# Stick-breaking values with the value tiles stationary and the weights moving, two heads side by side, and the result turned back

## The chip, the cores and the metric

The kernel runs on one core of one Trainium2 chip. The metric is the device time of one execution in microseconds. Where a profile is read, times are microseconds from the start of the profiled span. TensorE is PE in the rows (PEld is its weight load), VectorE is DVE, ScalarE is ACT, SyncE's queue is SPq.

## The reference

One step of a two-layer streaming trunk on 1024 prompt frames and 8 running streams of 16 frames with 2048 cached frames each. Each layer projects, runs two attention branches, and merges. The change touches the second branch (stick-breaking, 8 heads of 64) for the prompt only:

```python
def sb_attn_block(q, k, v, q_pos, k_pos):
    z = jnp.einsum('bqhd,bkhd->bhqk', q, k).astype(jnp.float32) * (HEAD_DIM ** -0.5)
    mask = k_pos[None, :] < q_pos[:, None]
    log_fail = jnp.where(mask, jax.nn.log_sigmoid(-z), 0.0)
    after = lax.cumsum(log_fail, axis=3, reverse=True) - log_fail
    a = jnp.where(mask, jnp.exp(jax.nn.log_sigmoid(z) + after), 0.0)
    return jnp.einsum('bhqk,bkhd->bqhd', a.astype(v.dtype), v)
```

The other branch (differential attention, 4 heads with values of 128) and the attention of the running streams over their caches ("samples") stay as they are.

## The kernel before, in words

Each layer has three phases: projection, attention, merge. The attention phase is a loop over `h`, four passes per layer, eight in all. A pass treats one head of the differential branch and two heads of the stick-breaking branch (columns `h*128-128` and on), and the caches of two streams in each branch.

All engines of a pass follow one list, `attention_steps()`. It has 16 items `n`: 0 to 7 are the query blocks of the differential branch, 8 to 15 those of the stick-breaking branch (query block `qb = n % 8`, so `qb + 1` key blocks). In the stage of item `n` the list has: `weights n` (VectorE; for n >= 8 two survival scans, L993, each with a product, L994), `scores` and `functions` of item n+1 (TensorE L774 and L776; ScalarE sigmoids L902, L903), the four transposes of one piece of cached keys (`key_t`, with L718 on TensorE), a chunk step of the samples (`c_chunk`, VectorE, L1014 to L1024), `values n-1` and `out n-1`, then the transposes of item n's weights (`prob_t`) merged with the samples' own rounds (`c_prob_t`, `c_values`, L821, which uses four strips of 32 columns), then `c_scores` (L759). Whichever engine meets a step of its own takes it in this order; nothing overtakes.

A *round* is one turn of the transposer: TensorE writes up to four transposed blocks to bank `r % 2` of `tr` (L718), and ScalarE (even `r`, L880) or VectorE (odd `r`, L948) copies them out. `r` counts up along the list, 132 rounds in a pass:

```python
    COPIER = [r % 2 for r in range(ROUNDS)]
...
                    def bank_free(r):

                        copied_one(pe, h, r - 2)
```

So a round starts when the round two before it is copied, and the copier of that one is the copier of this one.

`values n` waits for the copies of its weight rounds and for `o_ready` of the item before, then multiplies: stationary is the turned weight block (128 x 128), moving are the 64 value columns of a head; the result lies in `ov` with frames on partitions. `out n` (L1004, VectorE) copies it to `o_st`, and SP stores it (L669). A float32 matmul is two instructions, each with its weight load.

Of the kernel before, what the change touches and what calls it, by code (L numbers as in the profile page):

```python
# [15 lines left out]
P = 128  # L16
# [7 lines left out]
NP_T = SEQ // P  # L24
# [373 lines left out]
ITEMS = 2 * NP_T  # L398
# [6 lines left out]
def attention_steps():  # L405

    steps, r = [], 0  # L410

    def add(*step):
        steps.append(step)

    def rounds(kind, *what):
        nonlocal r
        add(kind, *what, r)
        r += 1

    def merged(*lists):  # L420


        total = max(len(x) for x in lists)
        for k in range(total):
            for x in lists:
                for call in x[k * len(x) // total:(k + 1) * len(x) // total]:
                    call[0](*call[1:])

    def slice_in(a):
        return [(rounds, "slice_t", a, which, half) for which in range(2) for half in range(2)]  # L430

    def sample_probs(i):
        return [(rounds, "c_prob_t", i, j) for j in range(KT // 4, -1, -1)]

    def sample_values(i):
        return [(add, "c_values", i, s) for s in range(NPIECE)]

    def scores(n, m):
        add("scores", n, m)
        if n < NP_T:  # L440
            add("max", n, m)

    def values(n):
        add("values", n)
        add("out", n)

    def chunk(i, ch):
        add("c_scores", i, ch)
        add("c_functions", i, ch)

    merged(slice_in(0))
    for m in range(2):
        scores(0, m)
        add("functions", 0, m)
    scan_next = []
    for n in range(ITEMS):
        i, q = n // 4, n % 4
        s = NPIECE - 1 - q
        keys = [(rounds, "key_t", i, s, c) for c in range(NC)]
        if q == 0:  # L460

            keys.insert(1, (rounds, "new_key_t", i))
        if n == NP_T - 1:
            merged(slice_in(1))
        work = [(add, "weights", n)]
        if n + 1 < ITEMS:
            work += [(scores, n + 1, 0), (add, "functions", n + 1, 0), (scores, n + 1, 1), (add, "functions", n + 1, 1)]
        work += [(add,) + step for step in scan_next]
        if q == 1 and 1 <= i <= 2:
            work.append((add, "c_max", i - 1))  # L470
        if n:
            work.append((values, n - 1))
        merged(keys, work)
        if q == 0:
            add("c_queries", i)
            chunk(i, NEW)
        if q == 1 and 1 <= i <= 2:
            add("c_exp", i - 1)
        probs = [(rounds, "prob_t", n, u, j) for u in range(1 if n < NP_T else 2) for j in range((n % NP_T + 4) // 4)]
        if i and q == 2:  # L480
            merged(sample_probs(i - 1), probs)
        elif i and q == 3:
            merged(sample_values(i - 1), probs)
            add("c_out", i - 1)
        else:
            merged(probs)
        scan_next = []
        if q == 0:
            scan_next.append(("c_chunk", i, NEW))
        chunk(i, s)  # L490
        scan_next.append(("c_chunk", i, s))
    for step in scan_next:
        add(*step)
    merged(sample_probs(CITEMS - 1), [(values, ITEMS - 1)])
    merged(sample_values(CITEMS - 1))
    add("c_out", CITEMS - 1)
    return steps, r


def phase_attention(nc, l, dram, const):  # L500
    scope, sbuf, psum = open_scope(nc)
# [8 lines left out]
    with scope:  # L510
# [14 lines left out]
        wt = sbuf("B_wt", [P, 2, SEQ])  # L525
        stats = [sbuf(f"B_stats{p}", [P, 8]) for p in range(2)]
        o_st = sbuf("B_o_st", [P, 4, P])

        k_in = [sbuf(f"B_k{s}", [P, PIECE, BLK]) for s in range(4)]
        v_in = [sbuf(f"B_v{s}", [P, PIECE, BLK]) for s in range(4)]  # L530
# [27 lines left out]
        new_key = {s[1]: s[-1] for s in STEPS if s[0] == "new_key_t"}  # L558
        last_key = {s[1:3]: s[-1] for s in STEPS if s[0] == "key_t"}
        last_slice = {s[1]: s[-1] for s in STEPS if s[0] == "slice_t"}  # L560
        last_prob = {s[1]: s[-1] for s in STEPS if s[0] == "prob_t"}
        last_cprob = {s[1]: s[-1] for s in STEPS if s[0] == "c_prob_t"}
        SBC = 2 * CHUNKS
# [35 lines left out]
        with nc.Block() as block:  # L599

            @block.sync
            def _(sp):
# [30 lines left out]
                def body(h, last):  # L633
                    for step in STEPS:
# [28 lines left out]
                        elif kind == "out":  # L663
# [1 line left out]
                            dst = dram["o_da" if n < NP_T else "o_sb"]  # L665
                            qb = n % NP_T
                            cols = bass.ds(h * P - P, P)
                            sp.wait_ge(S["o_ready"], h * ITEMS + (n + 1))
                            sp.dma_start(dst[qb * P:(qb + 1) * P, cols], o_st[:, n % 4, :]).then_inc(S[f"ost{n % 4}"], 16)  # L669
                            if n == NP_T - 1 and not last:  # L670

                                sp.wait_ge(S["pv_done"], h * ITEMS + NP_T)
                                load_slice(h + 1, nat_v[0], dram["v_da"][l], v_nat_sems[0])
                        elif kind == "c_out":
                            i = step[1]
                            row = bass.ds((h * 2 - 2 + i % 2) * DEC_SEQ + SEQ, DEC_SEQ)
                            sp.wait_ge(S["c_o_ready"], h * CITEMS + (i + 1))
                            for c in (1, 2, 3, 0):
                                sp.dma_start(dram["o_da" if i < 2 else "o_sb"][row, c * P:(c + 1) * P],
                                             co_st[c * DEC_SEQ:(c + 1) * DEC_SEQ, i % 2, :]).then_inc(S[f"cost{i % 2}"], 16)  # L680
# [19 lines left out]
            def _(pe):  # L700
# [8 lines left out]
                with pe.Fori(1, NC + 1) as h:  # L709
# [12 lines left out]
                    for step in STEPS:  # L722
# [61 lines left out]
                        elif kind == "values":  # L784
# [4 lines left out]
                            pe.wait_ge(S["o_ready"], h * ITEMS + n)  # L789
                            if qb == 0:  # L790
                                pe.wait_ge(v_nat_sems[a], h * 16 + 16)
                            for u in range(a + 1):
                                cols = slice(0, P) if a == 0 else slice(u * HD, (u + 1) * HD)
                                for j in range(qb + 1):
                                    last = nc.tensor.matmul(ov[:, cols], wt[:, u, j * P:(j + 1) * P], nat_v[a][:, j, cols],  # L795
                                                            start=(j == 0), stop=(j == qb))
                            last.then_inc(S["pv_done"], 1)
                        elif kind == "c_prob_t":
                            _, i, j, r = step
                            if j == KT // 4:  # L800
# [34 lines left out]
            def copy_round(eng, copy, h, step):  # L835
# [23 lines left out]
                elif kind == "prob_t":  # L859
# [2 lines left out]
                    turned(eng, h, r)  # L862
                    w = (min(4 * j + 4, n % NP_T + 1) - 4 * j) * P
                    copy(wt[:, u, 4 * j * P:4 * j * P + w], tr[:, r % 2, 0:w])
                elif kind == "c_prob_t":
                    _, i, j, r = step
                    eng.wait_ge(S["c_pv"], h * CITEMS + i)
# [58 lines left out]
            def _(dve):  # L926
# [16 lines left out]
                with dve.Fori(1, NC + 1) as h:  # L943
# [8 lines left out]
                    for step in STEPS:  # L952
# [43 lines left out]
                        elif kind == "out":  # L996
                            n = step[1]
                            dve.wait_ge(S["pv_done"], h * ITEMS + (n + 1))

                            dve.wait_ge(S[f"ost{n % 4}"], h * (4 * ITEMS) + 16 * (n // 4))  # L1000
                            if n < NP_T:
                                ins = nc.vector.tensor_scalar(o_st[:, n % 4, :], ov[:, 0:P], stats[n % 2][:, 4:5], None, ALU.mult)
                            else:
                                ins = nc.vector.tensor_copy(o_st[:, n % 4, :], ov[:, 0:P])  # L1004
                            ins.then_inc(S["o_ready"], 1)
                        elif kind == "c_chunk" and step[1] >= 2:
                            _, i, ch = step
# [484 lines left out]
```

## Time and profile before

| | us |
|---|---|
| median of 3 runs | 3612.14 |
| lowest, highest | 3611.72, 3617.63 |
| span of the profiled execution (first to last instruction) | 3607.5 |
| TensorE busy in the span | 3153.7 |
| mean granted TensorE clock, of full speed | 0.923 |

The profiled execution is given by its span; its own device time is not listed apart from the runs, whose median lies 4.6 us above the span. Busy times count overlapping matmuls once. In a row of the order of time the first number is the start, the second the length from the first start to the last modelled end of the merged instructions, `xN` their count, and the bracket the idle time of the engine before them with what ended it.

### The profile page before, as it was taken

Reading aid. Unit: us, or ns where it says so; the run is one execution under the profiler, and the core shown is the slowest. Engines: PE = TensorE matmul, PEld = TensorE weight load, DVE = VectorE, ACT = ScalarE, POOL = GpSimd, SP = SyncE. Lnnn points to the kernel's source line nnn. Section 1 sums busy time; section 2 is a strip of 40 time slices with the busy share of each in tenths; the row PEclk is TensorE's granted clock in tenths of the full one; section 3 lists DMA queues with packets and bytes.
Section 4 is the critical chain, followed back from the end, with each engine's and each line's share of the span. In section 5 each row is a group of like instructions: output and inputs, shape, how many; then the busy total and the mean of one; then the engine's idle time right before and its main releaser. Section 6 shows DMA issues by size and latency. Waiting matters only on the chain. (4 is left out here: it accounts for less than half of the span.)

```text
span 3607.5 us, 52841 instructions
## 1 busy us (share of the span) xinstructions
PE 3153.7 (87%) x19664; PEld 2367.0 (66%) x19664; DVE 1565.5 (43%) x2399; ACT 1003.8 (28%) x1751; POOL 0.2 (0%) x4
## 2 busy tenths in 40 slices
PE   6999999788888888869889999988888888886896
PEld 4888888455565555658678888875555555555685
DVE  4522200454564555655263121005645547355643
ACT  3001111343433434321030011114424344342211
POOL 0000000000000000000000000000000000000000
PEclk9999999888988889979989999999889899898898
DMA  4322221655554554354242222117455544552534
GB/s 170 137 96 93 81 87 47 219 197 175 166 170 147 195 181 145 122 194 140 94 147 100 94 93 96 73 69 242 166 176 179 198 162 150 177 180 92 191 129 162
DMA packets 288645, 516.62 MB, mean 143 GB/s; under 512 B 19040, under 2 KB 89824, under 8 KB 282208
## 3 DMA queue, kind: packets, MB, share of 16 engines
q1 hardware_dynamic: 288432, 513.72, 41.2%
q8 instruction: 140, 2.29, 0.3%
q14 instruction: 73, 0.60, 0.1%
HBM read 433.43 MB, written 84.93 MB: 144 GB/s over the span
## 5 line engine op out<-in xcount | busy, mean ns | idle before, releaser
L185 PE MATMUL A_acc<-A_w_hi,A_ht_hi 128*128 128x512 f32 x1728 | 676.2, 391 | 5.9 <-DVE A_w_lo L326 5.9
L185 PE MATMUL A_acc<-A_w_hi,A_ht_lo 128*128 128x512 f32 x1728 | 674.5, 390 | 0.0
L185 PE MATMUL A_acc<-A_w_lo,A_ht_hi 128*128 128x512 f32 x1728 | 674.3, 390 | 0.0
L185 PEld LDWEIGHTS A_acc<-A_w_hi,A_ht_hi 128*128 128x128 f32 x1728 | 325.7, 189 | 73.9 <-issue 6.6
L718 PE MATMUL B_tr<-ident,B_k 128*128 128x128 f32 x2048 | 335.8, 301 | 43.4 <-DVE B_ckt L948 27.3
L185 PEld LDWEIGHTS A_acc<-A_w_hi,A_ht_lo 128*128 128x128 f32 x1728 | 325.6, 188 | 68.2
L185 PEld LDWEIGHTS A_acc<-A_w_lo,A_ht_hi 128*128 128x128 f32 x1728 | 325.9, 189 | 67.3
L774 PE MATMUL B_sc<-B_kt,B_qt 64*128 64x512 f32 (+3 forms) x768 | 343.2, 556 | 7.7 <-DVE B_kt L948 7.7
L718 PEld LDWEIGHTS B_tr<-ident,B_k 128*128 128x128 f32 x2048 | 240.7, 152 | 162.4 <-issue 59.5
L948 DVE COPY B_ckt<-B_tr 128x512 f32<-128x512 f32 x272 | 186.8, 687 | 138.7 <-PE B_tr L718 138.1
L795 PE MATMUL B_ov<-B_nat_v,B_wt 128*128 128x64 f32 (+1 forms) x1728 | 231.1, 290 | 0.0
L718 PE MATMUL B_tr<-ident,B_ew 128*128 128x128 f32 x864 | 152.6, 297 | 83.6 <-DVE B_ckt L948 60.7
L795 PEld LDWEIGHTS B_ov<-B_nat_v,B_wt 128*128 128x128 f32 x1728 | 224.6, 209 | 0.0
L231 ACT ACTIVATE A_w_hi<-A_w_raw 128x2048 fp32r<-128x2048 f32 x48 | 89.4, 1908 | 467.4 <-PE A_acc L185 462.6
L774 PEld LDWEIGHTS B_sc<-B_kt,B_qt 64*128 64x128 f32 x768 | 133.0, 201 | 125.4 <-issue 123.6
L326 DVE TENSOR_TENSOR A_w_lo<-A_w_raw,A_w_hi 128x2048 fp32r<-128x2048 f32 x48 | 107.9, 2288 | 195.0 <-ACT A_w_hi L231 194.9
L373 DVE COPY A_stage<-A_acc 128x512 f32<-128x512 f32 x72 | 49.7, 691 | 295.6 <-PE A_acc L185 265.9
L759 PE MATMUL B_csc<-B_ckt,B_qzc 128*32 128x512 f32 x1024 | 157.8, 691 | 20.6 <-DVE B_co_st L1045 12.7
L718 PEld LDWEIGHTS B_tr<-ident,B_ew 128*128 128x128 f32 x864 | 98.6, 148 | 116.3 <-issue 59.3
L993 DVE TENSOR_TENSOR_SCAN B_surv<-B_fun 128x255 f32<-128x255 f32 (+7 forms) x128 | 172.3, 1346 | 0.0
L967 DVE TENSOR_REDUCE B_stats<-B_sc 128x1 f32<-128x256 f32 (+7 forms) x128 | 97.0, 758 | 159.4 <-PE B_sc L776 159.4
L880 ACT ACTIVATE B_ckt<-B_tr 128x512 f32<-128x512 f32 x240 | 143.6, 598 | 71.4 <-PE B_tr L718 70.8
(140 smaller groups left out, 3611.5 us busy)
## 6 DMA issues: line engine op xcount, KB each, us to landing
B_k<-in_cache_da_k SPq DMA_DIRECT2D x64, 1024.0 KB, 5.3
B_v<-in_cache_da_v SPq DMA_DIRECT2D x64, 1024.0 KB, 9.6
B_k<-in_cache_sb_k SPq DMA_DIRECT2D x64, 1024.0 KB, 5.3
B_v<-in_cache_sb_v SPq DMA_DIRECT2D x64, 1024.0 KB, 9.6
A_w_raw<-in_w_in SPq DMA_DIRECT2D x48, 1024.0 KB, 5.5
tmp_gates<-A_stage SPq DMA_DIRECT2D x72, 256.0 KB, 2.0
D_gate<-tmp_gates SPq DMA_DIRECT2D x72, 256.0 KB, 3.8
D_w_raw<-in_w_merge SPq DMA_DIRECT2D x32, 512.0 KB, 6.0
```

What stands on the lines that cost most here:

```text
L185: last = nc.tensor.matmul(acc[:, i % RING, :], h[:, k, t * P:(t + 1) * P], w[:, b, k, :], start=(n == 0), stop=(n == 3 * KC - 1))
L231: nc.scalar.activation(w_hi[:, blk_buf(blk), half * HALF:(half + 1) * HALF, :], w_raw[:, half, :].rearrange("p (k c) -> p k c", k=HALF), A ...
L326: nc.vector.tensor_tensor(w_lo[:, b, half * HALF:(half + 1) * HALF, :], w_raw[:, half, :].rearrange("p (k c) -> p k c", k=HALF), w_hi[:, b ...
L373: nc.vector.tensor_copy(stage[:, i % RING, :], acc[:, i % RING, :]).then_inc(S["psum_free"], 1)
L718: last = nc.tensor.transpose(tr[:, r % 2, j * P:(j + 1) * P], block_, ident[:, :])
L759: last = nc.tensor.matmul(csc[32 * c:32 * c + 32, 0:w], qzc[:, c, :], keys[:, c, :], start=True, stop=not masked)
L774: nc.tensor.matmul(sc[:, m, c:e], qkt[0][m * HD:(m + 1) * HD, qb * P:(qb + 1) * P], qkt[1][m * HD:(m + 1) * HD, c:e], start=True, stop=(e ...
L795: last = nc.tensor.matmul(ov[:, cols], wt[:, u, j * P:(j + 1) * P], nat_v[a][:, j, cols], start=(j == 0), stop=(j == qb))
L880: nc.scalar.activation(dst, src, ACT.Copy, scale=1.0 if scale is None else scale).then_inc(S["f_a"], 1)
L948: nc.vector.tensor_copy(dst, src).then_inc(S["f_v"], 1)
L967: nc.vector.tensor_reduce(out=stats[n % 2][:, m:m + 1], in_=sc[:, m, 0:(n + 1) * P], axis=AX.X, op=ALU.min)\
L993: step_(nc.vector.tensor_tensor_scan(out_, in_, in_, 1.0, ALU.mult, ALU.bypass))
```

## The change

For items 8 to 15 the operands of the value product change places. Stationary is now the value tile of one head (128 keys x 64), moving the turned weight block of that head (128 columns). The two heads write the two halves of the partitions of `ov` (columns 0 to 63 and 64 to 127 of the array). The result lies with head dimensions on partitions. VectorE copies it to the new buffer `o_sbt`, and a new round `o_t` turns it back one item later, behind the next item's values; the last item's is turned at once. The copier of that round writes `o_st`, and SP stores from there.

```diff
@@ def values(n):
         add("values", n)
         add("out", n)
+        if n > NP_T:
+            rounds("o_t", n - 1)
@@ end of attention_steps
     merged(sample_probs(CITEMS - 1), [(values, ITEMS - 1)])
+    rounds("o_t", ITEMS - 1)
     merged(sample_values(CITEMS - 1))
@@ SP
+                            if n < NP_T:
+                                sp.wait_ge(S["o_ready"], h * ITEMS + (n + 1))
+                                sp.dma_start(dst[qb * P:(qb + 1) * P, cols], o_st[:, n % 4, :]).then_inc(S[f"ost{n % 4}"], 16)
...
+                        elif kind == "o_t":
+                            n = step[1]
+                            copied_one(sp, h, step[-1])
+                            sp.dma_start(dram["o_sb"][(n - NP_T) * P:(n - NP_T + 1) * P, bass.ds(h * P - P, P)], o_st[:, n % 4, :])\
+                                .then_inc(S[f"ost{n % 4}"], 16)
@@ TensorE
-                            for u in range(a + 1):
-                                cols = slice(0, P) if a == 0 else slice(u * HD, (u + 1) * HD)
-                                for j in range(qb + 1):
-                                    last = nc.tensor.matmul(ov[:, cols], wt[:, u, j * P:(j + 1) * P], nat_v[a][:, j, cols],
+                            for j in range(qb + 1):
+                                if a == 0:
+                                    last = nc.tensor.matmul(ov[:, 0:P], wt[:, 0, j * P:(j + 1) * P], nat_v[0][:, j, :],
                                                             start=(j == 0), stop=(j == qb))
+                                else:
+
+                                    for u in range(2):
+                                        d = slice(u * HD, (u + 1) * HD)
+                                        last = nc.tensor.matmul(ov[d, 0:P], nat_v[1][:, j, d], wt[:, u, j * P:(j + 1) * P],
+                                                                start=(j == 0), stop=(j == qb))
                             last.then_inc(S["pv_done"], 1)
+                        elif kind == "o_t":
+                            n = step[1]
+                            pe.wait_ge(S["o_ready"], h * ITEMS + (n + 1))
+                            bank_free(r)
+                            transpose_round(r, [o_sbt[:, n % 2, :]])
@@ copy_round, either copier
+                elif kind == "o_t":
+                    n = step[1]
+                    eng.wait_ge(S[f"ost{n % 4}"], h * (4 * ITEMS) + 16 * (n // 4))
+                    turned(eng, h, r)
+                    copy(o_st[:, n % 4, :], tr[:, r % 2, 0:P])
@@ VectorE, out
+                                if n >= NP_T + 2:
+                                    turned(dve, h, turn_out[n - 2])
+                                ins = nc.vector.tensor_copy(o_sbt[:, n % 2, :], ov[:, 0:P])
```

A pass now has 140 rounds. The new ones have the numbers 76, 88, 96, 105, 114, 128, 138 and 139; a round that stood at number r before now stands at r plus the count of new ones ahead of it.

## Rows read from the trace of the kernel before

**Rows 1.** The page, busy time of each engine, share of the span, instructions.
```profile
PE 3153.7 (87%) x19664; PEld 2367.0 (66%) x19664; DVE 1565.5 (43%) x2399; ACT 1003.8 (28%) x1751; POOL 0.2 (0%) x4
```

**Rows 2.** TensorE's waits in total: for whom, us, times, longest.
```profile
PE B_tr L718 <- DVE B_ckt L948: 88.7, 82, 4.6
...
PE B_csc L759 <- DVE B_qzc L962: 19.6, 24, 0.9
```

**Rows 3.** Groups by shape, TensorE, the stick-breaking values.
```profile
L795 PE MATMUL B_ov<-B_nat_v,B_wt 128*128 128x64 f32 x1152 | 155.8, 297 | 0.0
```

**Rows 4.** Order of time, TensorE, third pass, items 9 and 10.
```profile
1211.58 0.66 PE L718 MATMUL B_tr<-ident,B_ew 128*128 128x128 f32 x2 [4.56 <-DVE B_ckt L948]
...
1222.35 1.81 PE L795 MATMUL B_ov<-B_nat_v,B_wt 128*128 128x64 f32 x8
```

**Rows 5.** Order of time, third pass, end of item 11.
```profile
1234.50 1.45 PE L795 MATMUL B_ov<-B_nat_v,B_wt 128*128 128x64 f32 x12
...
1234.99 0.61 ACT L880 ACTIVATE B_ckt<-B_tr 128x512 f32<-128x512 f32 x1
...
1235.88 1.95 PE L821 MATMUL B_csc<-B_v,B_pt 128*32 128x128 f32 x64
...
1237.76 0.66 PE L718 MATMUL B_tr<-ident,B_ew 128*128 128x128 f32 x4
...
1242.07 1.07 PE L759 MATMUL B_csc<-B_ckt,B_qzc 128*32 128x512 f32 x8 [0.47 <-DVE B_co_st L1045]
```

**Rows 6.** Order of time, third pass, item 13.
```profile
1261.30 0.06 DVE L1014 MEMSET B_csurv<- 128x1 f32 x1
...
1261.84 1.06 PE L718 MATMUL B_tr<-ident,B_k 128*128 128x128 f32 x8
...
1262.74 2.34 PE L795 MATMUL B_ov<-B_nat_v,B_wt 128*128 128x64 f32 x20
...
1264.20 0.69 DVE L948 COPY B_ckt<-B_tr 128x512 f32<-128x512 f32 x1
...
1264.92 0.83 PE L718 MATMUL B_tr<-ident,B_ew 128*128 128x128 f32 x6
...
1267.02 1.06 PE L759 MATMUL B_csc<-B_ckt,B_qzc 128*32 128x512 f32 x8
```

**Rows 7.** Order of time, third pass, values 13 and what follows.
```profile
1274.82 2.79 PE L795 MATMUL B_ov<-B_nat_v,B_wt 128*128 128x64 f32 x24
...
1276.38 0.68 DVE L948 COPY B_ckt<-B_tr 128x512 f32<-128x512 f32 x1
...
1277.44 0.27 PE L809 MATMUL B_tr<-ident,B_probs 128*16 128x128 f32 x1
```

**Rows 8.** Order of time, third pass, item 15.
```profile
1284.91 0.61 ACT L880 ACTIVATE B_ckt<-B_tr 128x512 f32<-128x512 f32 x1
1285.03 2.28 DVE L993 TENSOR_TENSOR_SCAN B_surv<-B_fun 128x1023 f32<-128x1023 f32 x1
...
1291.94 0.68 DVE L948 COPY B_ckt<-B_tr 128x512 f32<-128x512 f32 x1
...
1292.77 0.63 PE L718 MATMUL B_tr<-ident,B_ew 128*128 128x128 f32 x4 [2.43 <-DVE B_ckt L948]
...
1294.74 0.28 DVE L1004 COPY B_o_st<-B_ov 128x128 f32<-128x128 f32 x1
```

**Rows 9.** Stretches: start:end length, busy of PE, PEld, DVE, ACT, POOL, clock, DMA share, GB/s.
```profile
1211.58:1226.00 14.42, 14.42 (x49) 8.44 (x49) 7.71 (x13) 7.45 (x13) 0.00 (x0) 0.50 0.16 51
1064.85:1073.10 8.25, 7.70 (x122) 5.51 (x123) 4.10 (x8) 1.19 (x2) 0.00 (x0) 0.79 0.57 179
1292.77:1299.46 6.69, 6.13 (x122) 4.46 (x123) 4.10 (x8) 1.19 (x2) 0.00 (x0) 1.00 0.46 112
```

**Rows 10.** Order of time, TensorE, last values block, fourth and second pass.
```profile
1525.46 4.30 PE L795 MATMUL B_ov<-B_nat_v,B_wt 128*128 128x64 f32 x32
...
1081.27 6.93 PE L795 MATMUL B_ov<-B_nat_v,B_wt 128*128 128x64 f32 x32
```

More of the change, by code:

```diff
@@ L527, in phase_attention @@
         o_st = sbuf("B_o_st", [P, 4, P])
+        o_sbt = sbuf("B_o_sbt", [P, 2, P])
         k_in = [sbuf(f"B_k{s}", [P, PIECE, BLK]) for s in range(4)]
@@ L560, in phase_attention @@
         last_slice = {s[1]: s[-1] for s in STEPS if s[0] == "slice_t"}
+        turn_out = {s[1]: s[-1] for s in STEPS if s[0] == "o_t"}
         last_prob = {s[1]: s[-1] for s in STEPS if s[0] == "prob_t"}
@@ L667, in body @@
                             cols = bass.ds(h * P - P, P)
-                            sp.wait_ge(S["o_ready"], h * ITEMS + (n + 1))
-                            sp.dma_start(dst[qb * P:(qb + 1) * P, cols], o_st[:, n % 4, :]).then_inc(S[f"ost{n % 4}"], 16)
+                            if n < NP_T:
+                                sp.wait_ge(S["o_ready"], h * ITEMS + (n + 1))
+                                sp.dma_start(dst[qb * P:(qb + 1) * P, cols], o_st[:, n % 4, :]).then_inc(S[f"ost{n % 4}"], 16)
                             if n == NP_T - 1 and not last:
@@ L998, in _ @@
                             dve.wait_ge(S["pv_done"], h * ITEMS + (n + 1))
-                            dve.wait_ge(S[f"ost{n % 4}"], h * (4 * ITEMS) + 16 * (n // 4))
                             if n < NP_T:
+                                dve.wait_ge(S[f"ost{n % 4}"], h * (4 * ITEMS) + 16 * (n // 4))
                                 ins = nc.vector.tensor_scalar(o_st[:, n % 4, :], ov[:, 0:P], stats[n % 2][:, 4:5], None, ALU.mult)
                             else:
-                                ins = nc.vector.tensor_copy(o_st[:, n % 4, :], ov[:, 0:P])
+                                if n >= NP_T + 2:
+                                    turned(dve, h, turn_out[n - 2])
+                                ins = nc.vector.tensor_copy(o_sbt[:, n % 2, :], ov[:, 0:P])
                             ins.then_inc(S["o_ready"], 1)
```

## The prediction

> **What bounds the kernel now.** I read the page first: TensorE is busy 87% of the span, VectorE 43% [rows 1]. That average says "anything taken from TensorE is won", and it is to be distrusted: the change touches only the second half of each of eight passes (four head pairs in two layers). There the second view, TensorE's waits, shows 88.7 us spent waiting for VectorE to free a transpose bank, with waits up to 4.6 us, and 19.6 us for VectorE's small query copy [rows 2]. So the third view is the order of time, wait by wait, of one pass (the third; the other seven repeat its intervals to some 0.01 us except where the clock differs). In it I look at each values block for what released the TensorE instruction behind it.
>
> **Price of a values block.** Today one block of keys costs 4 instructions (two heads, each matmul in two instructions); the whole branch has 8 x 36 x 4 = 1152 [rows 3]. At the full clock 20 of them take 2.18 us to the next start and 24 take 2.62 us [rows 6, 7]: 0.109 us each, with 64 columns moving. After the change 128 move. The nearest rows with 128 moving columns are the sample branch's, which puts four 32-column strips side by side: 64 instructions in 1.88 us, 0.0294 each, so 0.118 for a set of four [rows 5]. If strips of 64 overlap as these do, a set is two instructions, 0.059 each. Bounds: 0.029 (the row itself) below, 0.118 (no overlap) above; I take 0.059, since the strips of the row overlap. Gross saving 1152 x (0.109 - 0.059) = 57.6 us at the full clock.
>
> **Price of a turn.** 64 transposes. Eight of them take 0.9 us to the values block behind [rows 6], 0.11 us each, and an edge between array shapes costs something: 12 x 0.109 = 1.31, the sample block starts at 1.38, so 0.07 us [rows 5]. I take 0.15 us; bounds 0.11 and 0.3. The Trainium skill, TensorEngine Tiling (Array Packing), Key Properties, says that a change of tiling mode drains TensorE. A turn stands between two tiled blocks, so by that rule it adds two drains; estimated as a matmul's 0.29 us less its 0.11 us spacing, 0.18 us, that would be 64 x 2 x 0.18 = 23 us if none were hidden. The row shows 0.07 us for such an edge; I keep to the row.
>
> The turn is late by one item (o_t of n-1 stands behind the values of n), so it does not wait for the copy of its own block; only the last of a pass does. The copy out of the first bank costs VectorE what it costs today (0.28 us). The second copy, 64 in all, falls to ScalarE six times in eight and to VectorE twice. SP's store moves from VectorE's copy to the turned one; nothing on TensorE's path waits for it, I cost it at nothing, and the loads queued behind it have tens of microseconds.
>
> **What really decides: the round numbers.** Copiers alternate by round number: even ScalarE, odd VectorE, and a round's bank is free when the round two before is copied. Each o_t takes a number, so from item to item the copiers of the key and weight rounds are swapped, then swapped back. Item by item, against the third pass, cumulative:
>
> Item 9 (values 8): TensorE idles 4.56 us behind VectorE's copy [rows 4]. All of the saving vanishes. 0.
>
> Item 10: the clock is at half; 8 instructions take 1.6 us to the next start (1.81 to the last one's end [rows 4]), afterwards 8 x 0.118 = 0.94, a turn 0.21: -0.45.
>
> Item 11: values 1.38 becomes 0.71, but the turn needs the bank that held key round 86, now copied by ScalarE after its sigmoids. That copy starts at 1234.99 and lasts 0.61 [rows 5], and the block would be over before it: the turn waits some 0.45. With 0.15 for itself the item adds -0.05: cumulative -0.5.
>
> Item 12: TensorE waits 0.92 us for VectorE's query copy, which comes from VectorE's own chain (the longest of the 19.6 us [rows 2]). The saving of 0.8 us is absorbed. -0.5.
>
> Item 13: VectorE has the first and third of the four key rounds (101, 103) where it has the second and fourth today, so the third's copy stands ahead of the two chunk steps. These start at 1261.30 today and last 2.9 us, to 1264.20 [rows 6]. The third key round is turned at about 1262.3 (half of the eight from 1261.84), copied by 1263.05: the chunk steps start 1.75 us later and end at 1265.95. Then come the value copy and the turned copy (105, VectorE's): 1266.4. Only then is the bank free for weight round 107, which today follows straight on the one at 1264.92. Its 2 blocks, the next 4, VectorE's copy (0.4) and the last 2 end at 1267.75 instead of 1267.02 [rows 6]: +0.73. The 1.0 us saved in the block is gone, and the cumulative shift is +0.2.
>
> Item 14: parity is as today. TensorE finishes the block 1.2 us earlier, but the second round behind it needs key round 113, copied by VectorE from 1276.38 to 1277.06 [rows 7]; TensorE can start at 1277.12 instead of 1277.44: -0.3. The four pairs of rounds behind run slightly better with the bigger copies on ScalarE: -0.15. Cumulative -0.25.
>
> Item 15, the main term. VectorE has two survival scans and two products, 1285.03 to 1291.94, without a gap; then it copies the third key round, and TensorE, idle for 2.43 us, starts the first weight round at 1292.77 [rows 8]. In the new numbering the third key round is 126 (ScalarE) and the fourth 127 (VectorE), and VectorE reaches 127 only after the chunk's scan and product: 1292.54 to 1294.74, 2.2 us [rows 8]. Weight round 129 needs that bank. VectorE also takes the second key round instead of the first ahead of the scans; ScalarE copies it today from 1284.91 for 0.61 us, and the scan begins at 1285.03 [rows 8]: 0.45 us later. So the first weight round starts 2.2 + 0.45 = 2.65 us later: cumulative +2.4. Nothing behind it gives this back: samples, c_out, the last chunk of scores and its scan follow one another.
>
> Clock. TensorE's idle grows from 2.43 us to about 6.4 (1.4 us of block saved, 2.65 later). After 4.56 us idle the granted clock was 0.50 for 14.4 us; after 2.43 us it stayed at 1.00 in the third pass, while the second pass had 0.76 there and needed 8.25 us for what takes the third 6.69 [rows 9]: 1.6 us. TensorE is busy for 6.13 of these 6.69 us [rows 9], so half clock all through would add at most 6.1. I take 2.5, nearer to the row; bounds 0 and 6.1.
>
> Tail. The last block, 32 instructions, takes 4.2 us with the clock rising in it, and 6.86 at half clock throughout [rows 10]; these two kinds are four passes each. Afterwards about 3.0 or 3.8. But here stand two turns, and the second waits for VectorE's copy of a block just finished: 0.2 latency, 0.5 wait (as c_out's 0.47), two turns of 0.15 to 0.2: about 1.1 in all (the 0.47 is in [rows 5]). And in a slow pass the sample block starts earlier at half clock. -0.15 and -1.1; mean -0.6. Bounds -2 and +0.6.
>
> Sum per pass: 2.4 + 2.5 - 0.6 = +4.3 us; eight passes: +34 us. Against the profiled span, 3607.5 + 34 = 3641.5; the median of the runs is 4.6 us above that span, so 3646.
>
> **Rivals.** (a) *TensorE sets the pace after all*, the other side: VectorE reaches round 127 in time and the blocks' saving arrives at the end: 57.6 - 64 x 0.22 - 8 x 0.7 = 38 us, 3574. It decides from the point where the bank of weight round 129 is free before the samples' first piece is over, at about 1288.7; today the neighbouring copy starts 1291.94 [rows 8], behind 6.9 us of scans. For it: 87% busy. Against: the idle before the weight round stands in all eight passes. (b) *The shift without the clock*: idle of 6 us doesn't cost speed. 8 x (2.4 - 0.6) = +14, 3627. Against it is [rows 9]. (c) *The halves don't overlap*: 0.118 us per instruction. Items 11, 12, 15 absorb it, items 10, 13, 14 lose some 0.6 together, the tail 2: 8 x (4.3 + 2.6) = +55, 3667. Against it is the sample branch's rate. (d) *Balance*: small earlier starts in the first half of the branch, where the half clock lasts 14.4 us in six passes and some 4 to 6 us less in two, cancel the late one: 3612, within 0.2% (7 us, about what a measurement of this kernel can tell from no change).
>
> **Numbers.** Main 0.57 (3625 to 3665), (a) 0.12, (b) 0.14, (c) 0.08, (d) 0.09. Main, (b) and (c) are slower: 0.79; faster 0.12, same 0.09. Phases of the clock are drawn anew in each pass (3 us in item 10, 5 in the tail), some 8 us over all. The range 3604 to 3672 leaves out (a) and the far ends.
>
> **What would show it.** L795 instructions 64 wide, two in 0.12 us. Item 15's first weight round starts behind a key copy by VectorE that follows the chunk product, with 6 us idle before it, at the same wait in all passes; granted clock there near 0.5. In item 13 a wait of some 1.8 us before the second weight round. TensorE's busy time down, its idle up by more. I am wrong if VectorE's key copy does not follow the chunk product, if the clock holds over 6 us, or if a wait on ScalarE after its sigmoids is larger than 0.45 us.

## The result, and the profile after

The median of the changed kernel is 3630.93 us (6 runs, 3627.92 to 3640.37), that of the kernel before, run beside it, 3611.15 us. The ratio is 1.0068, 95% interval 1.0045 to 1.0092: slower by 0.7%, some 25 us. One execution of experiment 5 (6004.71 us) and one of the kernel before beside it (7628.07 us) were slow ones, which the ratios leave out and the medians hold. The profiled execution has a span of 3626.1 us against 3607.5. The page of the changed kernel, busy times:

```profile
PE 3120.0 (86%) x19728; PEld 2292.3 (63%) x19728; DVE 1578.1 (44%) x2431; ACT 1009.1 (28%) x1783; POOL 0.2 (0%) x4
```

TensorE is busy for 33.7 us less than in [rows 1], and the span is 18.6 us longer: its idle grew by 52 us. The waits of TensorE in the changed kernel (for whom, us, times, longest; VectorE's and ScalarE's round copies are now at L974 and L906) say where:

```profile
PE B_tr L729 <- DVE B_ckt L974: 110.2, 68, 5.8
...
PE B_csc L770 <- DVE B_qzc L988: 23.5, 24, 1.5
...
PE B_tr L729 <- DVE B_o_st L974: 13.2, 8, 1.7
```

Against [rows 2], the wait for VectorE's key copies grew from 88.7 to 110.2 us in fewer and longer pieces (5.8 us instead of 4.6), the wait for its query copy from 19.6 to 23.5, and one is new: 13.2 us in 8 pieces, one in each pass, for VectorE's copy of a turned block. The groups by shape of the changed kernel, TensorE:

```profile
L811 PE MATMUL B_ov<-B_wt,B_nat_v 128*64 128x128 f32 x1152 | 84.4, 296 | 0.0
...
L729 PE MATMUL B_tr<-ident,B_o_sbt 128*128 128x128 f32 x64 | 21.3, 333 | 4.4 <-ACT B_ckt L906 2.6 <-DVE B_o_sbt L1032 1.8
```

The first row answers to [rows 3]. The mean of one is 296 ns against 297, since a row's length runs to the modelled end, which covers the overlap of pipelined matmuls; what changed is the distance of the starts, and it must be read in the order of time. The third pass again, items 11, 13 and 14 (start, length, instructions):

```profile
1232.36 0.88 PE L811 MATMUL B_ov<-B_wt,B_nat_v 128*64 128x128 f32 x12
1233.42 0.33 PE L729 MATMUL B_tr<-ident,B_o_sbt 128*128 128x128 f32 x1 [0.18 <-ACT B_ckt L906]
...
1261.05 1.31 PE L811 MATMUL B_ov<-B_wt,B_nat_v 128*64 128x128 f32 x20
...
1262.29 0.33 PE L729 MATMUL B_tr<-ident,B_o_sbt 128*128 128x128 f32 x1
...
1262.53 0.65 PE L729 MATMUL B_tr<-ident,B_ew 128*128 128x128 f32 x4
...
1264.27 0.28 DVE L1032 COPY B_o_sbt<-B_ov 128x128 f32<-128x128 f32 x1
1264.47 0.28 DVE L974 COPY B_o_st<-B_tr 128x128 f32<-128x128 f32 x1
...
1264.80 1.55 PE L729 MATMUL B_tr<-ident,B_ew 128*128 128x128 f32 x8 [1.62 <-DVE B_o_st L974]
...
1274.94 1.53 PE L811 MATMUL B_ov<-B_wt,B_nat_v 128*64 128x128 f32 x24
...
1276.86 0.27 PE L830 MATMUL B_tr<-ident,B_probs 128*16 128x128 f32 x1
...
1285.22 1.10 PE L729 MATMUL B_tr<-ident,B_k 128*128 128x128 f32 x8 [0.75 <-ACT B_ckt L906]
```

Twelve instructions of the block and the wait behind it take 1.06 us where [rows 5] had 1.38. In item 13 twenty take 1.24 us where [rows 6] had 2.18: 0.062 us each. Then the turn, then the first weight round at 1262.53; VectorE copies the block at 1264.27 and the turned block at 1264.47, and only then, after 1.62 us of idle, come the other three rounds. In item 14 the sample round stands 1.92 us behind the block's start, 2.62 in [rows 7]; at its end (1285.22) the third key round waits 0.75 us for ScalarE. Item 15:

```profile
1285.12 2.28 DVE L1019 TENSOR_TENSOR_SCAN B_surv<-B_fun 128x1023 f32<-128x1023 f32 x1
...
1286.25 1.75 PE L811 MATMUL B_ov<-B_wt,B_nat_v 128*64 128x128 f32 x28
...
1287.93 0.33 PE L729 MATMUL B_tr<-ident,B_o_sbt 128*128 128x128 f32 x1
...
1288.19 1.08 PE L842 MATMUL B_csc<-B_v,B_pt 128*32 128x128 f32 x32
...
1292.03 0.15 DVE L1046 COPY B_csurv<-B_csurv 128x1 f32<-128x1 f32 x1
...
1293.63 0.69 DVE L1052 TENSOR_TENSOR B_probs<-B_csurv,B_csig 128x512 f32<-128x512 f32 x1
1294.24 0.68 DVE L974 COPY B_ckt<-B_tr 128x512 f32<-128x512 f32 x1
...
1295.07 1.09 PE L729 MATMUL B_tr<-ident,B_ew 128*128 128x128 f32 x4 [5.80 <-DVE B_ckt L974]
```

The block ends early, TensorE is through with the first sample piece at 1289.3, and idles until 1295.07. VectorE has its scans and products until 1292.03, the chunk's scan and product (1293.63) and then, at 1294.24, the key copy that frees the bank: the order that the list gives, one step later than in [rows 8]. The tail of the third pass:

```profile
1312.31 2.62 PE L811 MATMUL B_ov<-B_wt,B_nat_v 128*64 128x128 f32 x32
...
1314.86 0.33 PE L729 MATMUL B_tr<-ident,B_o_sbt 128*128 128x128 f32 x1
...
1315.42 0.33 PE L729 MATMUL B_tr<-ident,B_o_sbt 128*128 128x128 f32 x1 [0.23 <-DVE B_o_sbt L1032]
1315.72 3.70 PE L842 MATMUL B_csc<-B_v,B_pt 128*32 128x128 f32 x128
```

32 instructions in 2.55 us, the late turn, 0.23 us of idle for VectorE's copy, the second turn, the samples: 3.41 us from the block to the samples, where the block alone takes 4.30 or 6.93 in [rows 10]. The last view, stretches of the changed kernel (length, busy of PE, PEld, DVE, ACT, POOL, clock, DMA share, GB/s):

```profile
1264.80:1271.10 6.30, 6.21 (x24) 2.47 (x24) 5.10 (x5) 2.17 (x4) 0.00 (x0) 0.73 0.19 67
1295.07:1297.95 2.88, 2.88 (x36) 2.07 (x37) 0.74 (x2) 0.00 (x0) 0.00 (x0) 0.50 0.01 5
1295.07:1304.01 8.94, 8.38 (x122) 6.04 (x123) 2.06 (x6) 1.19 (x2) 0.00 (x0) 0.72 0.54 185
```

From the first weight round of item 15 to the next scores the clock is 0.72 on the mean, 0.50 until the second weight round, and the stretch takes 8.94 us; the same work takes 6.69 at 1.00 in [rows 9]. Behind the new wait of item 13 it is 0.73. In the tail, from 1314.86 to 1319.35, it is 1.00.

To add it up, the mean of the eight passes, worked out from the starts in the order of time (us):

| from, to | before | changed |
|---|---|---|
| second half's first transpose to values 8 | 29.92 | 30.01 |
| values 8 to second weight round of item 9 | 5.34 | 5.26 |
| to values 9 | 10.01 | 10.54 |
| to values 10 | 11.82 | 11.59 |
| to values 11 | 14.80 | 14.86 |
| to values 12 | 13.44 | 13.49 |
| to values 13 | 12.08 | 13.65 |
| to values 14 | 11.28 | 11.35 |
| to first weight round of item 15 | 6.67 | 8.81 |
| to the scores behind it | 6.89 | 8.88 |
| to values 15 | 7.71 | 8.31 |
| to the end of the samples | 11.16 | 7.85 |
| sum | 141.12 | 144.60 |

3.5 us per pass, 28 us in eight. The rest of the span, in which nothing was changed, is 9.2 us shorter, 1.2 per pass. Most of it, 8.4 us, lies in the six places where one pass follows another in the same layer: from the last pair sum of a pass to the first values block of the next they take 27.65 us on the mean instead of 29.05, at a mean granted clock of 0.68 instead of 0.62. Why the slow stretches fall otherwise there is open.

### The profile page after: what moved, and what is told of

Its sections match the earlier page's. It is cut to its first block and busy times, and to the rows that moved or that the text cites. A ratio compares the mean times of both kernels' runs of the same rounds, so it can differ in the third digit from the quotient of the medians.

```text
span 3626.1 us, 53251 instructions
## 1 busy us (share of the span) xinstructions
PE 3120.0 (86%) x19728; PEld 2292.3 (63%) x19728; DVE 1578.1 (44%) x2431; ACT 1009.1 (28%) x1783; POOL 0.2 (0%) x4
## 5 line engine op out<-in xcount | busy, mean ns | idle before, releaser
L729 PE MATMUL B_tr<-ident,B_k 128*128 128x128 f32 x2048 | 336.9, 303 | 45.6 <-DVE B_ckt L974 23.5
L974 DVE COPY B_ckt<-B_tr 128x512 f32<-128x512 f32 x272 | 186.8, 687 | 143.0 <-PE B_tr L729 142.5
L974 DVE COPY B_wt<-B_tr 128x512 f32<-128x512 f32 (+3 forms) x160 | 88.2, 551 | 174.1 <-PE B_tr L729 174.1
L906 ACT ACTIVATE B_ckt<-B_tr 128x512 f32<-128x512 f32 x240 | 143.6, 598 | 67.2 <-PE B_tr L729 67.1
L842 PE MATMUL B_csc<-B_v,B_pt 128*32 128x128 f32 x4096 | 136.9, 288 | 0.0
```

What stands on the lines that cost most here:

```text
L729: last = nc.tensor.transpose(tr[:, r % 2, j * P:(j + 1) * P], block_, ident[:, :])
L842: last = nc.tensor.matmul(csc[32 * c:32 * c + 32, 0:P], pt[:, j, 32 * c:32 * c + 32], v_in[s][:, j % PIECE, c * P:(c + 1) * P], start=(j = ...
L906: nc.scalar.activation(dst, src, ACT.Copy, scale=1.0 if scale is None else scale).then_inc(S["f_a"], 1)
L974: nc.vector.tensor_copy(dst, src).then_inc(S["f_v"], 1)
```

## The experiments

Each run stands against the kernel before, timed beside it. "Numbering" is the theory of the prediction: the turns are cheap, the blocks get faster, and what costs is that a round number decides who copies and what is waited for.

**1. Old copiers.** In the changed kernel, rounds that existed before keep their copier; turns go to ScalarE.

```diff
-    COPIER = [r % 2 for r in range(ROUNDS)]
+    TURNS = [s[-1] for s in STEPS if s[0] == "o_t"]
+    COPIER = [0 if r in TURNS else (r - sum(t < r for t in TURNS)) % 2 for r in range(ROUNDS)]
```

> The changed kernel, but every round that existed before keeps the copier it had before, and the eight turn rounds are all copied by ScalarE. Theory 'numbering' (the turn rounds are cheap, what costs is that they shift which copy is waited for and who makes it): item 13 goes back to its old length (-1.6 us per pass against the changed kernel), and in item 15 the turn round now waits for the third key copy, which VectorE makes behind its scans, so the first weight round starts about 1.1 us earlier than in the changed kernel, not the whole 2.1. Sum about -2.7 us per pass, -22 us, that is within 0.3% of the kernel before (3612). Theory 'turns cost by themselves' (64 transposes, edges between array shapes, 64 copies): copiers do not matter, the time stays at 3631 within 5 us.

Measured: 3601.44 us, ratio 0.9981 (0.9964 to 0.9998). TensorE has the same work and the copies are the same; only who makes them differs (ScalarE has 1815 instructions instead of 1783, VectorE 2399 instead of 2431), and the loss is gone. That the turns' own cost makes the loss is refuted. The turns are not free, though: experiment 2, timed in the same session without them, is 22 us faster than this one. The third pass, item 15 of this kernel:

```profile
1281.16 0.68 DVE L975 COPY B_ckt<-B_tr 128x512 f32<-128x512 f32 x1
...
1281.90 0.47 PE L730 MATMUL B_tr<-ident,B_o_sbt 128*128 128x128 f32 x1 [4.74 <-DVE B_ckt L975]
1282.31 1.94 PE L843 MATMUL B_csc<-B_v,B_pt 128*32 128x128 f32 x32
1284.17 1.12 PE L730 MATMUL B_tr<-ident,B_ew 128*128 128x128 f32 x4
```

The third key round is VectorE's again and copied at 1281.16, ahead of the chunk; now the turn (1281.90) waits for it, 4.74 us. Values 12 to 13 take 12.58 us on the mean instead of 13.65. The distance from the block's start to the first weight round shrank only from 8.81 to 8.65, not by 1.1: the sample piece between turn and round now stood behind an idle and ran at granted clock 0.50, 1.86 us in this pass (1282.31 to 1284.17).

**2. Operands exchanged, no turn,** on the kernel before. The result of the prompt's stick-breaking branch is left turned.

```diff
+                                    for u in range(2):
+                                        d = slice(u * HD, (u + 1) * HD)
+                                        last = nc.tensor.matmul(ov[d, 0:P], nat_v[1][:, j, d], wt[:, u, j * P:(j + 1) * P],
+                                                                start=(j == 0), stop=(j == qb))
```

> The kernel before with the operands of the value product exchanged and nothing else: no turn, so the stick-breaking result of the prompt is left turned in each 128 x 128 block. Theory 'numbering': the savings of items 12 and 15 are absorbed by VectorE's waits, items 10, 11, 13, 14 keep 0.7, 0.7, 0.6 and 0.3 us and the tail 2.7 us per pass; 5 us times 8 = -40, less up to 16 us where the longer idle in item 15 (3.8 us) halves the clock: 3572 to 3590. Theory 'TensorE sets the pace': all of the blocks' saving arrives, 1152 x 0.055 = 63 us at full clock, more where the clock is slow: 3545 or less.

Measured: 3578.97 us, ratio 0.9915 (0.9898 to 0.9932), about 31 us won where 1152 instructions each became 0.05 us cheaper, 57 us. Item 15 of its third pass:

```profile
1269.44 1.75 PE L800 MATMUL B_ov<-B_wt,B_nat_v 128*64 128x128 f32 x28
1271.12 1.08 PE L826 MATMUL B_csc<-B_v,B_pt 128*32 128x128 f32 x32
1276.02 1.09 PE L718 MATMUL B_tr<-ident,B_ew 128*128 128x128 f32 x4 [3.82 <-DVE B_ckt L953]
```

The 28 instructions are through 1.5 us earlier than before (1.68 us to the next start for 3.17), and the weight round still stands 6.58 us behind the block's start, 6.67 before: the saving became idle, 3.82 us for 2.43. From that round to the scores it then takes 8.58 us on the mean, 6.89 before. Most of what was won lies in the tail: 6.93 us on the mean instead of 11.16, without a slow one among the eight. "TensorE sets the pace" asked for 3545 or less and is refuted.

**3. Turn without exchange.** The old operands with the new rounds; the branch's result is turned once too often.

```diff
-                                    for u in range(2):
-                                        d = slice(u * HD, (u + 1) * HD)
-                                        last = nc.tensor.matmul(ov[d, 0:P], nat_v[1][:, j, d], wt[:, u, j * P:(j + 1) * P],
+                            for u in range(a + 1):
+                                cols = slice(0, P) if a == 0 else slice(u * HD, (u + 1) * HD)
+                                for j in range(qb + 1):
+                                    last = nc.tensor.matmul(ov[:, cols], wt[:, u, j * P:(j + 1) * P], nat_v[a][:, j, cols],
```

> The changed kernel with the old operands (weights stationary, 64 value columns moving), turn rounds, their copies and the numbering kept; so the stick-breaking result of the prompt is turned once too often. Theory 'numbering': items 13 and 15 show the same waits as in the changed kernel (first weight round of item 15 behind VectorE's key copy, its distance from the values block before it about 8.8 us), blocks of items 12, 13 and 15 cost nothing more, items 10 and 11 cost 0.6 each, the tail 2.8: +4 us per pass, 3631 + 32 = 3663. Theory 'edges between array shapes cost': here the turn stands between blocks of one shape, and the time comes out near 3631 or below, the slower blocks paid for by the missing drains.

Measured: 3661.13 us, ratio 1.0139 (1.0116 to 1.0162). Item 15 of its third pass:

```profile
1292.56 3.24 PE L806 MATMUL B_ov<-B_nat_v,B_wt 128*128 128x64 f32 x28
1295.63 0.28 PE L729 MATMUL B_tr<-ident,B_o_sbt 128*128 128x128 f32 x1
...
1301.47 1.08 PE L729 MATMUL B_tr<-ident,B_ew 128*128 128x128 f32 x4 [4.54 <-DVE B_ckt L969]
```

The first weight round is 8.91 us behind the block's start, as in the changed kernel (8.81), though this block takes 3.07 us and that one 1.68. The delay is the rounds', not the block's. So the exchange is worth 30 us inside the changed kernel and 30 without turns by the medians; by the ratios it is 26 and 31.

**4. One copier.** In the changed kernel the fourth key round of item 15 goes to ScalarE.

```diff
+    COPIER[next(s[-1] for s in STEPS if s[:4] == ("key_t", 3, 0, NC - 1))] = 0
```

> The changed kernel with one copier changed: the fourth key round of item 15 (round 127) is copied by ScalarE, which idles there, instead of VectorE. Theory 'numbering': the first weight round of item 15 starts at once behind the samples' first piece (2.9 us after the values block instead of 8.8), the third waits some 3 us for VectorE's copy of the first; the following scores come about 5 us per pass earlier, partly because TensorE's idle stays below 3.5 us and the clock stays up: 3631 - 43 = 3588 (3580 to 3600), below the kernel before. If the wait stood there for another reason (weights not ready, a TensorE edge), nothing changes: 3631 within 5 us.

Measured: 3598.59 us, ratio 0.9966 (0.995 to 0.9982), at the upper end of what was expected. Its third pass:

```profile
1271.60 1.75 PE L812 MATMUL B_ov<-B_wt,B_nat_v 128*64 128x128 f32 x28
...
1274.55 0.66 PE L730 MATMUL B_tr<-ident,B_ew 128*128 128x128 f32 x4
...
1280.52 0.66 PE L730 MATMUL B_tr<-ident,B_ew 128*128 128x128 f32 x4 [2.71 <-DVE B_wt L975]
```

The first weight round stands 2.95 us behind the block; the third waits 2.71 us for VectorE's copy of the first, as foreseen. One number in a list is worth 32 us by the medians.

**5 and 6. All of item 15's rounds to ScalarE, with the change and without it.** On experiment 1 and on the kernel before, the same lines:

```diff
+    for s in STEPS:
+        if s[:3] == ("key_t", 3, 0) or s[:2] == ("prob_t", 15):
+            COPIER[s[-1]] = 0
```

> The changed kernel with the old copiers for the old rounds, ScalarE for the turn rounds, and ScalarE for all key and weight rounds of item 15, where it has no other work. Theory 'numbering' (VectorE's copies behind the survival scans are what TensorE waits for in item 15): the turn no longer waits, the first weight round starts 2.9 us after the values block, the third follows without VectorE. Against the run with old copiers alone (3601) item 15 is 7.5 us per pass shorter: 3541 (3530 to 3560). If something else bounds item 15 the time stays at 3600.

> The kernel before, with nothing changed but item 15's key and weight rounds copied by ScalarE. Theory 'numbering': the wait of 2.43 us and the waits of the later rounds go, -3.9 us per pass: 3612 - 31 = 3581 (3570 to 3590). Beside the change with the same copiers it prices the change itself once VectorE's copies are out of the way: the values blocks are then on the path in items 10, 11, 13, 15 and the tail, so the change should be worth 35 to 45 us between the two.

Measured: 3549.75 us, ratio 0.9836 (0.9801 to 0.9871), with the change, and 3575.69 us, ratio 0.9914 (0.9882 to 0.9945), without it. Third passes, with the change and then without:

```profile
1272.30 1.75 PE L815 MATMUL B_ov<-B_wt,B_nat_v 128*64 128x128 f32 x28
...
1275.25 0.66 PE L733 MATMUL B_tr<-ident,B_ew 128*128 128x128 f32 x4
...
1281.97 1.07 PE L774 MATMUL B_csc<-B_ckt,B_qzc 128*32 128x512 f32 x8 [0.55 <-DVE B_co_st L1077]
```

```profile
1272.38 3.24 PE L798 MATMUL B_ov<-B_nat_v,B_wt 128*128 128x64 f32 x28
...
1276.56 0.66 PE L721 MATMUL B_tr<-ident,B_ew 128*128 128x128 f32 x4
...
1283.28 1.07 PE L762 MATMUL B_csc<-B_ckt,B_qzc 128*32 128x512 f32 x8 [0.55 <-DVE B_co_st L1048]
```

From the block on neither kernel waits for a key or weight copy any longer, and the blocks' lengths (1.68 and 3.17 us) now reach the next step: 2.95 and 4.18 us to the weight round. Under equal copiers the change is worth 26 us, less than the 35 to 45 expected: the tails differ by 1.0 us a pass, not 3, since the second turn waits there and the slow tails of the kernel before (11.16 us on the mean) were mostly gone from this one as well (8.59).

**7. Work put into the wait.** Five matmuls that nobody reads, behind the first sample piece of item 15 of the changed kernel.

```diff
+                            if (i, s) == (2, 0):
+                                pe.wait_ge(S["s_free"], h * (2 * ITEMS) + 2 * ITEMS)
+                                for _ in range(5):
+                                    nc.tensor.matmul(sc[:, 0, 0:BLK], ident[:, :], nat_v[1][:, 0:4, :], start=True, stop=True)
```

> The changed kernel with five idle matmuls of 512 columns (about 4.3 us, into a score bank that nobody reads then) behind the samples' first piece of item 15, inside the 5.8 us for which TensorE waits. They add work and take no wait away. Theory 'the long idle costs clock': the first weight round starts where it did, but at full clock, and the stretch to the next scores takes 6.7 instead of 8.9 us: -2.1 us per pass, 3631 - 17 = 3614. If the slow stretch has nothing to do with the idle, nothing changes (3631) or it gets slower.

Measured: 3619.19 us, ratio 1.0027 (1.0001 to 1.0053), against 1.0068 for the changed kernel. Its third pass, item 15, and then the stretch from the first weight round to the next scores:

```profile
1282.89 1.75 PE L811 MATMUL B_ov<-B_wt,B_nat_v 128*64 128x128 f32 x28
...
1285.84 4.56 PE L848 MATMUL B_sc<-B_nat_v,ident 128*128 128x512 f32 x10
1291.70 0.63 PE L729 MATMUL B_tr<-ident,B_ew 128*128 128x128 f32 x4 [1.30 <-DVE B_ckt L978]
```

```profile
1291.70:1298.39 6.69, 6.14 (x123) 4.46 (x124) 2.07 (x6) 1.19 (x2) 0.00 (x0) 1.00 0.57 178
```

The round starts 8.81 us behind the block, as without the added work, and from there to the next scores it is 6.69 us in all eight passes, at clock 1.00, where the changed kernel had 8.88 on the mean. The clock term is therefore the idle's: 2.2 us per pass. Added work made the kernel faster, by 12 us and not by the 17 expected. Two passes lost time elsewhere: values 11 to 12 took 18.84 and 18.69 us there, at a mean granted clock of 0.60, against 12.9 to 13.8 us in the changed kernel. One pass of experiment 3 (18.77) and one of experiment 4 (18.92) show the same without the added work; what brings it about is open.

**8. Both heads in one half of the columns,** one after the other, on the changed kernel.

```diff
-                                        last = nc.tensor.matmul(ov[d, 0:P], nat_v[1][:, j, d], wt[:, u, j * P:(j + 1) * P],
+                                        last = nc.tensor.matmul(ov[0:HD, u * P:(u + 1) * P], nat_v[1][:, j, d], wt[:, u, j * P:(j + 1) * P],
```

> The changed kernel with both heads' products in the same half of the array's columns, one head after the other (so the second head's result lies beside the first and the output's second head is not computed rightly). Theory 'the two halves overlap': the 28 instructions of item 15's block take 0.107 to 0.118 us each instead of 0.054, about 3.1 us instead of 1.6; items 10 and 11 lose 0.5 each, the tail 1.7 to 2, the rest is absorbed: +2.8 us per pass, 3631 + 22 = 3653. If the rate comes from the narrower weight load and not from overlap, the block keeps its 1.6 us and the time its 3631.

Measured: 3652.57 us, ratio 1.0131 (1.0095 to 1.0167). Its third pass:

```profile
1292.39 3.27 PE L810 MATMUL B_ov<-B_wt,B_nat_v 128*64 128x128 f32 x28
1295.59 0.33 PE L729 MATMUL B_tr<-ident,B_o_sbt 128*128 128x128 f32 x1
```

28 instructions in 3.20 us, 0.114 each, with weight loads of 64 columns and 128 moving columns as in the changed kernel. So the narrower load alone gives nothing. That the 0.060 there is overlap can be seen in the single starts of its trace: they lie in pairs 0.007 us apart, one instruction for each half, and the pairs 0.110 apart; here each start is 0.109 behind the last. The edit also took away the alternation of the heads, so two halves filled one after the other were not tried.

**9. The same cure at item 9.** On experiment 5, item 9's fourth key round and its two weight rounds go to ScalarE, and `c_exp` stands behind the next chunk's scores.

```diff
-        if s[:3] == ("key_t", 3, 0) or s[:2] == ("prob_t", 15):
+        if s[:3] == ("key_t", 3, 0) or s[:2] == ("prob_t", 15) or s[:4] == ("key_t", 2, 2, 3) or s[:2] == ("prob_t", 9):
```

> The run with ScalarE copying item 15's rounds, and the same cure at item 9: its fourth key round and both weight rounds go to ScalarE, and the exponential of the samples' scores (which waits for VectorE's maximum) stands behind the next chunk's scores instead of ahead of the weight rounds. Theory 'the wait is for whichever engine copies behind VectorE's chain': the 4.4 us wait after values 8 goes or shrinks to under 1 us there, some of it coming back at the next item's second or third key round behind VectorE's products (1.5 us saved), and the clock no longer drops to half for the 10.9 us after it (3 us saved): -4.5 us per pass, 3550 - 36 = 3514 (3505 to 3535). If the wait is only passed on and the clock still falls, 3545 to 3555.

Measured: 3513.26 us, ratio 0.9724 (0.969 to 0.9758), the best version. TensorE in its third pass, items 9 and 10:

```profile
1180.43 0.82 PE L733 MATMUL B_tr<-ident,B_ew 128*128 128x128 f32 x4
...
1187.44 2.01 PE L733 MATMUL B_tr<-ident,B_k 128*128 128x128 f32 x8 [1.52 <-ACT B_ckt L910]
```

No wait of 4.4 us; a smaller one, 1.52 us, stands at item 10's third key round, for ScalarE. Values 8 to values 9 takes 8.9 to 9.3 us instead of 12.5 to 16.1 in experiment 5. In five passes the clock falls later instead, and values 9 to 10 takes 13.8 to 14.2 us, against 11.6 on the mean there; the net is 4.5 us per pass. The copiers and the place of `c_exp` were changed together, so their shares are not known.

**10. Turn at once.** On experiment 5, each turn right behind its own values.

```diff
-        if n > NP_T:
-            rounds("o_t", n - 1)
+        if n >= NP_T:
+            rounds("o_t", n)
```

> The run with ScalarE copying item 15's rounds, but each turn right behind its own item's values instead of one item later, so TensorE waits for VectorE's copy of the block just finished. In the tail this wait is 0.23 us of idle and 0.35 us of time lost beside a turn that is ready. Theory 'the late turn hides the copy': items 10, 11, 13, 14 and 15 lose 0.4 to 1.0 us each (more where VectorE is in a scan when the block ends, as in items 10 to 14), the tail gains 0.2: +2 to +5 us per pass, 3550 + 16 to 40, say 3575. Theory 'VectorE is there in time': 3550 within 5 us.

Measured: 3671.53 us, ratio 1.0166 (1.0136 to 1.0196). TensorE's waits:

```profile
PE B_tr L732 <- DVE B_o_sbt L1035: 132.9, 64, 5.0
```

All 64 turns wait, 2.1 us each on the mean, for a copy that VectorE does behind its scans; the mean clock is 0.913. Against experiment 5 that is 122 us, where 25 (16 to 40) were expected, about five times too little: I counted the copy and not the queue ahead of it, the very mistake that item 15 warns of.

## Why the prediction was right, point by point

*Block price.* 0.059 us taken, 0.060 to 0.062 measured to the next start; the paired starts (experiment 8) show that it is overlap.

*Turn price.* 0.15 us taken, 0.24 to 0.26 measured at full clock where nothing is waited for (1262.29 to 1262.53 and 1287.93 to 1288.19). With the plain transpose at 0.11, the two edges cost about 0.15 together. The single starts of the traces bear it out: from the last instruction of item 15's block to the first of the samples are 0.202 us in experiment 2 and 0.460 with the turn between them in the changed kernel, so the turn adds 0.26; where the block has the full width too (kernel before and experiment 3) it is 0.205 and 0.322, so it adds 0.12. The Trainium skill, TensorEngine Tiling (Array Packing), Key Properties, has a change of mode drain the engine; my estimate by it was 0.47 for a turn with two drains. The trace stands between my price and that estimate; 64 turns at 0.26 make 17 us, of the 22 between experiments 1 and 2.

*Item 9, nothing won; item 12, absorbed.* Right: 4.44 us of wait instead of 4.56; 14.86 and 13.49 us instead of 14.80 and 13.44, the query wait up to 1.5 us.

*Items 10 and 11.* -0.45 and -0.05 predicted. In the third pass, where the clock rose within the block of item 10, -0.7; item 11 +0.06, with the turn's 0.18 us wait for ScalarE where I had 0.45. The mean of item 10 is spoilt by the clock: one pass of the changed kernel warmed early, two of the kernel before.

*Item 13.* +0.73 predicted, with the second weight round at 1.8 us of wait. The wait is 1.62 us, and values 12 to 13 grew by 0.9 us where the clock held (12.97). What I did not see is that in the other six passes the clock falls behind this wait, and it takes 13.7 to 13.95 us. The mean is +1.57. The wait alone does not decide it: in the two passes where the clock held, it was 1.75 us.

*Item 14.* The one step that failed outright. The step to the samples' rounds came 0.70 us earlier, and the scores behind them 7.44 instead of 7.91 us after the block: predicted -0.45, measured -0.47. It did not carry over: the third key round then waits 0.75 us for ScalarE's copy of the first, which stands behind two sigmoids. Values 13 to 14 takes 11.35 us, 11.28 before: +0.07 where I had -0.45. A wait on ScalarE behind its sigmoids of more than 0.45 us was one of my own signs of being wrong, and here it is. VectorE's scans start when they would have, so the next term is unharmed.

*Item 15.* The scans to the first weight round: +2.65 from the key rounds; VectorE's chain from values 13 to the weight round grew from 17.95 to 20.13 us, 2.2, as -0.45 + 2.65 says. Experiments 1 and 4 show the cause.

*Clock.* 2.5 us taken, 2.0 measured (6.89 to 8.88 us), and experiment 7 shows that the idle is its cause. For the second pass of before I wrote 0.76; its row in [rows 9] has 0.79.

*Tail.* The term that was mis-sized: -0.6 predicted, -2.7 measured (+0.6 to the block, -3.3 behind it), outside its bounds. Two things. Where the tail of before ran at 8.7 us, it now takes 7.85, -0.85, where I had -0.15. And the slow kind, 13.6 to 13.8 us in four passes of eight, did not occur at all. Experiment 3, with old operands, had one such pass in eight, and experiment 8, with slow blocks and 9.6 us, none; so slow blocks alone do not bring the slow kind. What does was only observed, not shown: the granted clock over these tails is 0.57 in the slow kind and 0.91 to 0.93 in the changed kernel.

*The sum.* 4.3 us per pass predicted in the second halves; 3.5 measured. On one side the clock in item 13 (0.7), item 9 (0.5) and the lost gain of item 14 (0.5) were missing, on the other 0.5 us of the clock term and 2.1 us of tail. That they nearly cancel is luck. The rest of the span gave back 1.2 us, by where the slow stretches fell, which was not predicted either. 34 us predicted; the ratio, 0.0068 of 3611, makes it 25, and the medians themselves 20.

*The rivals.* The time does not choose between the main line (3646) and rival (b) (3627), which lies nearer to the 3631 measured. The rows do: the clock is 0.50 behind the long idle, and 2.0 us per pass are lost there, which (b) has at nothing. Rival (a) is refuted by the first weight round, 8.81 us behind the block instead of 6.67; rival (c) by the 0.060 us, and (d), no change, by the interval of the ratio, 1.0045 to 1.0092.

## What to carry to other kernels

When a change adds a step to a list from which assignments are derived (round numbers, banks, copiers), write out the old and the new assignment around every engine that runs long operations, and read what stands ahead of each copy in its queue; here that was worth more than the matmuls, in both directions. A shorter stretch of the busiest engine is won only where the next release is not another's: find the first wait behind each shortened stretch. And when a regression looks like the price of the new work, run the new work under the old assignment first: the change was sound, and with other copiers and one step moved (experiment 9) it went from 0.7% slower to 2.8% faster. Most of that is the copiers' and not the change's: with item 15's copiers alone the kernel before is 0.9% faster too, and the change is worth 26 us on top; item 9's cure was not tried without the change.

## What was not expected of the hardware

Two 64-column halves of the array overlap almost fully in float32 when their matmuls alternate: 0.060 us per instruction of 128 moving columns (experiment 8 has 0.114 in one half alone). In an idle of 5.8 us behind VectorE the clock falls to its lower level, 1.2 GHz, and it is still there between the first and the second weight round of item 15 (granted clock 0.50; the stretch takes 2.88 us, 1.57 at 1.00 in the kernel before). Even 1.62 us of idle in item 13 was followed by a mean of 0.73 over 6.3 us in the third pass, while 1.75 us in the first and seventh was not. A transpose put between a block of 64-column tiles and the samples' strips of 32 adds 0.26 us; behind a block of full width it adds 0.12. Filling the idle with useless matmuls kept it at 1.00 and made the kernel 12 us faster in the medians.
